# Sample cross-attention scores on TensorE from turned key tiles, and an earlier copy of the turned cross weights

### What does this kernel compute?

```python
def cross_attend(x, g_cross, w_mq, w_mo, mk, mv):
    q = (rms_norm(x, g_cross) @ w_mq).reshape(B, T, MEM_HEADS, MEM_DH)
    s = jnp.einsum('bqhd,bkhd->bhqk', q, mk).astype(jnp.float32) * (MEM_DH ** -0.5)
    p = jax.nn.softmax(s, axis=-1)
    o = jnp.einsum('bhqk,bkhd->bqhd', p, mv.astype(jnp.float32)).reshape(B, T, D)
    return o.astype(w_mo.dtype) @ w_mo
...
hp = hp + cross_attend(hp, g_cross[l], w_mq[l], w_mo[l], mk, mv)                    # prompt: one shared memory
hs = hs + cross_attend(hs, g_cross[l], w_mq[l], w_mo[l], cache_mem_k[l], cache_mem_v[l])  # sample: a cache of its own each
```

### Which lines change?

TensorE turns the key tiles (8 transposes for each of 16 half tiles), ScalarE copies them out of PSUM, and TensorE multiplies them with the query's columns, one column at a time, into PSUM; ScalarE copies all scores out at the end. VectorE keeps its dot products. A key slot is free after its transposes. Second, ScalarE copies a block's turned cross weights ahead of the next block's exponentials.

```diff
+        MEMKT = [at("t", 1024 * i, 1024) for i in range(2)]
...  (SyncE)
-  sp.wait_ge(*((s["tile_used_dve"], DB * GRP + bb + 1) if before == "mk" else (s["cpv_done"], bb + 1)))
+  sp.wait_ge(*((s["mk_turned"], NMEM * bb + NMEM) if before == "mk" else (s["cpv_done"], bb + 1)))
...  (ScalarE)
                 for st in prompt + [prompt[-1] + 1]:
+                    if st > prompt[0]:
+                        q = st - 1
+                        act.wait_ge(s["ce_turned"], q + 1)
+                        if q >= 2:
+                            act.wait_ge(s["co_ready"], q - 1)
+                        act.copy(CET[q % 2], PS[:, 4:6, :].rearrange("p a c -> p (a c)")).then_inc(s["ceT_ready"], 1)
                     if st in prompt:
                         act.wait_ge(s["cmax_ready"], st + 1)
...
                         last.then_inc(s["cexp_done"], 1)
-                    if st > prompt[0]:
-                        q = st - 1
-                        act.wait_ge(s["ce_turned"], q + 1)
-                        if q >= 2:
-                            act.wait_ge(s["co_ready"], q - 1)
-                        act.copy(CET[q % 2], PS[:, 4:6, :].rearrange("p a c -> p (a c)")).then_inc(s["ceT_ready"], 1)
...
-                    for b in range(DB):
-                        expert_step(g, ("mk", b))
+                    for n in range(DB * NMEM):
+                        act.wait_ge(s["mk_turned"], n + 1)
+                        if n >= 2:
+                            act.wait_ge(s["mk_scored"], n - 1)
+                        act.copy(MEMKT[n % 2], turn_banks(n)).then_inc(s["mk_copied"], 1)
+                    act.wait_ge(s["mk_scored"], DB * NMEM)
+                    act.copy(CS, PS[:, 4, 0:DB * NMEM * H]).then_inc(s["mk_copied"], 1)
                     act.wait_ge(s["cs_scored"], 1)
...  (VectorE)
                     for b in range(DB):
-                        mtile_arrived(dve, b)
-                        dve.wait_ge(s["cqb_ready"], b + 1)
-                        t = SLOT[b % 2].rearrange("p (j x) -> p j x", j=NMEM)
-                        q = PS[:, 2 * (b % 2):2 * (b % 2) + 2, :].rearrange("p a c -> p (a c)")
-                        link(tt(t, t, q.unsqueeze(1).broadcast_to([P, NMEM, D]), ALU.mult))
-                        dve.tensor_reduce(CS4[:, b], SLOT[b % 2].rearrange("p (j h d) -> p j h d", j=NMEM, h=H), AX.X, ALU.add
-                                          ).then_inc(s["tile_used_dve"], 1)
                         expert_step(g, ("mk", b))
-                    dve.wait_ge(s["tile_used_dve"], DB * GRP + DB)
+                    dve.wait_ge(s["mk_copied"], DB * NMEM + 1)
...  (TensorE)
                     pe.wait_ge(s["co_taken"], NBLK)
-                    for b in range(DB):
-                        if b >= 2:
-                            pe.wait_ge(s["tile_used_dve"], DB * GRP + b - 1)
-                        for i in range(2):
-                            last = pe.matmul(PS[:, 2 * (b % 2) + i, :], sel[0:DB, b, :], QR[0:DB, SMP, 512 * i:512 * i + 512],
-                                             start=True, stop=True)
-                        last.then_inc(s["cqb_ready"], 1)
-                        expert_step(g, ("mk", b))
+                    def mem_scores(n):
+                        pe.wait_ge(s["mk_copied"], n + 1)
+                        b = n // NMEM
+                        for h in range(H):
+                            for k in range(2):
+                                last = pe.matmul(PS[:, 4, H * n + h:H * n + h + 1], MEMKT[n % 2][:, P * (2 * h + k):P * (2 * h + k) + P],
+                                                 XT[:, 2 * h + k, SEQ + b:SEQ + b + 1], start=(k == 0), stop=(k == 1))
+                        last.then_inc(s["mk_scored"], 1)
+                    for n in range(DB * NMEM):
+                        b, j = n // NMEM, n % NMEM
+                        mtile_arrived(pe, b)
+                        if n >= 2:
+                            pe.wait_ge(s["mk_copied"], n - 1)
+                        for k in range(KD):
+                            o = D * j + P * k
+                            last = pe.transpose(turn_banks(n)[:, P * k:P * k + P], SLOT[b % 2][:, o:o + P], ident)
+                        last.then_inc(s["mk_turned"], 1)
+                        if n:
+                            mem_scores(n - 1)
+                    mem_scores(DB * NMEM - 1)
```

More of the change, by code:

```diff
@@ L281 @@
         hrstd_done mix_ready x_again done_stored final_ready mkr_loaded mkr_turned mkT_done mv_loaded cs_ready
-        cmax_ready cexp_done ce_turned ceT_ready co_ready co_taken cqb_ready cs_scored ccolmax_turned
-        cmaxbc_ready csexp_done cesum_ready cz_ready ccoef_ready cpv_done com_ready crow_ready sk_loaded
+        cmax_ready cexp_done ce_turned ceT_ready co_ready co_taken mk_turned cs_scored ccolmax_turned
+        cmaxbc_ready csexp_done cesum_ready cz_ready ccoef_ready mk_copied mk_scored cpv_done com_ready crow_ready sk_loaded
         sk_turned skT_done rqp_ready rqp_taken rs_ready rs_taken xb_ready gelu_done weight_ready y_ready u_used
```

### Where does the old version spend its time?

The page is one execution under the profiler, slowest core; times in us unless marked ns, Lnnn a source line. Parts: engine busy times, 40 slices in busy tenths (PEclk is TensorE's granted clock), DMA queues, the critical chain, the costliest instruction groups (busy, mean ns, idle before and its releaser), DMA issues.

```text
span 2165.4 us, 17784 instructions
## 1 busy us (share of the span) xinstructions
PE 1454.9 (67%) x6236; PEld 649.0 (30%) x6236; DVE 1341.7 (62%) x2863; ACT 206.0 (10%) x465; POOL 1081.7 (50%) x1126
## 2 busy tenths in 40 slices
PE   6989999888523429999343599992007993005998
PEld 3434455335511214433220134650002220001222
DVE  3888853443898865611789721777999906994101
ACT  3113400011000000011100001110000000000000
POOL 1521102210146656555544445567777777776773
PEclk9999999899766659999655799996558997557999
DMA  7888415985689989999989989999999999999997
GB/s 283 318 310 309 171 66 202 353 309 174 243 337 401 406 350 394 404 363 348 407 335 356 353 330 344 387 358 409 409 409 409 409 409 410 410 411 409 409 409 300
DMA packets 219129, 748.24 MB, mean 346 GB/s; under 512 B 20400, under 2 KB 25264, under 8 KB 208672
## 3 DMA queue, kind: packets, MB, share of 16 engines
q0 software_dynamic: 160368, 616.91, 73.0%
q1 hardware_dynamic: 50480, 121.24, 15.2%
q10 hardware_dynamic: 8192, 8.95, 1.2%
HBM read 736.98 MB, written 10.04 MB: 345 GB/s over the span
## 4 chain that ended last, share of the span: by engine, by line
PE 43%; DMA 23%; DVE 14%; POOL 10%; issue 7%; ACT 1%; SPq 0%; DVEq 0%; ACTq 0%; POOLq 0%
PE ps L1920 18%; DMA arena<-in_peer_u,arena 13%; PE ps L1704 12%; POOL arena L656 10%; DVE arena L1344 7%; DMA arena<-in_peer_v,arena 6%; PE ps L2105 4%; DVE arena L1007 4%; DMA arena<-in_cache_diff_k,arena 2%; PE ps L1808 1%; PE ps L2095 1%; DMA arena<-in_cache_diff_v,arena 1%; PE ps L2118 1%; DMA arena<-in_consts 1%; PE ps L1661 1%
## 5 line engine op out<-in xcount | busy, mean ns | idle before, releaser
L656 POOL DMA_INDIRECT arena<-in_peer_u,arena x520 | 488.1, 939 | 382.0 <-DVE arena L1344 214.5
L1344 DVE CUSTOM_DVE_ANT_0 arena<-arena,ps 128x1024 f32<-128x1024 f32 x512 | 610.6, 1218 | 60.9 <-DMA arena<-in_peer_u,arena 44.9
L656 POOL DMA_INDIRECT arena<-in_peer_v,arena x520 | 495.1, 952 | 283.0 <-PE ps L1920 151.5
L1920 PE MATMUL ps<-arena 128*32 128x512 f32 x2048 | 556.5, 603 | 11.3 <-DMA arena<-in_peer_v,arena 5.8
L1704 PE MATMUL ps<-arena 128*128 128x512 f32 x896 | 413.0, 616 | 7.8 <-ACT arena L709 7.8
L1920 PEld LDWEIGHTS ps<-arena 128*32 128x32 f32 x2048 | 151.5, 110 | 382.1 <-issue 282.2
L1704 PEld LDWEIGHTS ps<-arena 128*128 128x128 f32 x896 | 172.3, 197 | 228.8 <-issue 218.4
L1007 DVE TENSOR_TENSOR arena<-arena 128x256 f32<-128x256 f32 (+11 forms) x299 | 189.1, 667 | 32.4 <-DMA arena<-bias_lines 11.2
L1911 PE MATMUL ps<-arena 128*128 128x128 f32 x4 | 1.5, 374 | 290.7 <-DVE arena L1007 290.7
L1007 DVE TENSOR_TENSOR arena<-arena,ps 128x512 f32<-128x512 f32 (+6 forms) x59 | 48.9, 831 | 224.2 <-PE ps L1704 86.9
L650 POOL DMA_INDIRECT arena<-in_cache_diff_v,arena x32 | 31.2, 975 | 206.3 <-PE ps L1808 183.7
(11 more groups left out here) (231 smaller groups left out, 1206.5 us busy)
## 6 DMA issues: line engine op xcount, KB each, us to landing
arena<-in_w_pq SPq DMA_DIRECT2D x12, 2048.0 KB, 18.1
arena<-in_w_in SPq DMA_DIRECT2D x7, 2048.0 KB, 12.1
arena<-in_w_out SPq DMA_DIRECT2D x6, 2048.0 KB, 14.5
arena<-in_w_mq SPq DMA_DIRECT2D x6, 2048.0 KB, 17.9
arena<-in_w_mo SPq DMA_DIRECT2D x6, 2048.0 KB, 19.6
arena<-in_peer_u,arena POOLq DMA_INDIRECT x520, 10.8
arena<-in_peer_v,arena POOLq DMA_INDIRECT x520, 14.1
arena<-in_cache_mem_k SPq DMA_DIRECT2D x8, 1024.0 KB, 6.9
```

The costliest lines, as they stand in the source:

```text
L656: return pool.indirect_dma_start(slot, None, table[0], bass.IndirectOffsetOnAxis(idx.bitcast(U32), 0))
L1344: dve.tensor_tensor_reduce(row, row, x_copy(b), 1.0, 0.0, ALU.mult, ALU.add, DOTS[:, k:k + 1]).then_inc(s["u_used"], 1)
L1920: last = pe.matmul(PS[32 * j:32 * j + 32, 6 + half, :], window(n, i, j), row[:, 512 * half:512 * half + 512], start=(n == 0 and i == 0), s ...
```

### What were the times without the change?

| | before |
|---|---|
| median of 3 runs (lowest to highest) | 2168.11 us (2166.53 to 2170.78) |
| the profiled execution's own time, its span | 2167.25 us, 2165.4 us |
| busy, TensorE / weight loads / VectorE / ScalarE / GpSimd | 1454.9 / 649.0 / 1341.7 / 206.0 / 1081.7 us |
| mean granted TensorE clock | 0.831 of full |
| moved by DMA, mean | 748.24 MB, 346 GB/s |
| chain that ended last, by engine | PE 43%, DMA 23%, DVE 14%, POOL 10%, issue 7%, ACT 1% |

### Did it help?

Change in run time: -0.84%.

| | before | after |
|---|---|---|
| median (lowest to highest), 5 runs each | 2169.61 us (2166.53 to 2175.54) | 2151.75 us (2149.22 to 2161.4) |
| ratio, 95% interval | | 0.9916 [0.9895, 0.9936] |
| profiled execution: time, span | 2167.25 us, 2165.4 us | 2149.22 us, 2147.4 us |
| busy, TensorE / VectorE / ScalarE | 1454.9 / 1341.7 / 206.0 us | 1500.9 / 1308.8 / 222.6 us |
| mean granted TensorE clock | 0.831 | 0.839 |

The kernel became 17.9 us faster, by the ratio 0.6 to 1.1%. TensorE works 46 us more and VectorE 33 us less, but neither number is the gain. The share of the transfers in the chain rose from 23 to 29%, at the cost of TensorE and VectorE (2 points each).

A forecast was written before the change was run, and what follows sets the result against it. VectorE was taken to pace the key stage, with transfers binding next. About 10 us from the stage plus 8 from the moved copy and a little more made 20, or 8 at low clock; 14 was taken: 2154 us, range 2143 to 2167.

The forecast's parts named there:

- VectorE paces the stage: Key-score stage, 1118 to 1200 us: VectorE busy 81.72 of 82 us; the change takes 36.5 us of its work away.
- the transfers are the next bound: Same stage: 30.1 MB at 417 GB/s take 72 us, so about 10 us can go, not 36.
- The moved copy gives 5 to 8 us: Ahead of the stage: VectorE's 9.45 us wait for block 2's product goes, but transfers give back only part of it.
- At a low clock the scores end late and only 8 us remain: Key-score stage: with TensorE at its lower clock, scores end late while row slots stand full; about 8 us gain remains.
- 14 as the middle: Whole kernel: 14 us forecast gain, giving 2154 us, with about 20 us for a rising clock and 8 for a low one.
- the 89 reckoned: TensorE's score work in the stage near the lower clock: 16 half tiles x 5.54 = 89 us; about half at the upper.
- The two durations added up to 5.54 us: TensorE per half tile: eight turns, 1.97 us, and eight one-column products, 3.57 us, both from stretches after idle time.
- 20 us for a rising clock: Whole kernel, TensorE's clock rising: 10 + 8 and a little more from fuller transfers, about 20 us gained.
- The copies out of PSUM overlap the products: Key-score stage: ScalarE's 1.02 us copies of the turned half tiles overlap TensorE's products.
- the strongest way to a slower kernel: Key-score stage: TensorE stays at lower clock and waits out every copy, 105 us, about 2182 us total; chance of slower 0.11.
- The gain carries to the end: Behind the stage: the softmax chain is unchanged and the rest of the kernel follows it, so the gain stays.

### Why was the prediction right?

The kernel was forecast at 2154 us, 14 us faster, and measured 2151.75 us, 17.9 us faster (ratio 0.9916 [0.9895, 0.9936]). The main cause, in one sentence: VectorE's 36.5 us of key products in a stage that it alone paced were replaced by TensorE work beside it, so that the expert rows and key tiles came at 412 in place of 370 GB/s and the stage took 81.7 in place of 93.0 us; and an earlier copy took away a 9.45 us wait of VectorE ahead of it. Below, the stage runs from TensorE's first work on the sample's scores to the maximum over them, and the stretch from VectorE's score maximum of block 3 to the same end; over the stretch the change gained 21.0 us, from one trace of each kernel.

- **VectorE paces the stage, and the transfers are the next bound, so about 10 us go and not 36.** Right, and the size too: with the scores on TensorE alone the stretch fell by 11.8 us and the kernel from 2172.75 to 2161.8 us. With half of the key bytes left out (beside half of TensorE's score products) the stage fell from 81.7 to 74.7 us, and the kernel from 2151.64 to 2145.97 us, while with only half of the products left out the stage stayed at 81.7 us: the bytes set its end.
- **The moved copy gives 5 to 8 us, because the transfers give back part of the 9.45.** The step that failed in size. With the copy moved alone the stretch fell by 9.5 us and the kernel from 2172.75 to 2163.92 us: in the traces nothing was given back. The transfers had no lead to win during the wait: GpSimd, with no free slot left, stood still for 11.61 us, and 220 GB/s moved where 410 did after the change. And no lead was needed: VectorE then ran 12 dot products back to back in 13.7 us, before the change (1093.9 to 1107.6 us) as after it (1085.5 to 1099.2 us), so the rows were there in both and the whole wait was lost time.
- **At a low clock the scores end late and only 8 us remain; hence 14 as the middle.** The clock stayed low, as feared: 0.50 from 1118 to 1182 us. But TensorE needed 77 us in place of the 89 reckoned. The two durations added up to 5.54 us were taken alone, each behind idle time and at a clock of 0.50; back to back at the same clock the half tiles came every 5.0 us, which makes about 7 of the 11 us (68.7 us from 1109.3 to 1178.0, where the sum reckons 75.6), and the first three, with a mean clock of 0.70, make the other 4. TensorE started 8.4 us earlier than TensorE's score work of before and was done 4 us before VectorE's last dot products. With half of its products left out it was done 21.7 us earlier and the kernel took 2151.64 us, the same. So the low clock cost nothing, and the sum of the two gains, 21 us at the end of the stage, was the better middle. That 14 came near 17.9 is in part luck: it lay between 20 us for a rising clock and 8 for a low one, and the clock that came was the one for which 8 were reckoned.
- **The copies out of PSUM overlap the products.** Right: the products show no idle time before them, so the strongest way to a slower kernel (105 us for the stage) did not come up.
- **The gain carries to the end.** Nearly: of the 21.0 us at the sample's score maximum, 18.0 are left in the span of the profiled executions. Of the missing 3, 1.2 us are a later arrival at block 3's maximum, ahead of the stretch; the other 1.8 are lost behind it, and no run isolated where. Single executions of one kernel differ by more than that (2166.53 to 2175.54 us before), so it may be no loss at all.

### What carries over to other kernels?

When an engine fills a stage, look at what share of their later peak rate the transfers already have in it: here 370 of about 415 GB/s, which limited the gain of freeing 36.5 us of VectorE to about 10 before anything was built (11 came). The engine that takes the work over may be nearly full and at half its clock, as long as it ends before the next bound; to know, shorten its work and see if the end moves. And search a stage in front of such a bound for waits caused by program order alone: moving one 1 us copy ahead of work that depends on a later step gave nearly half of the gain.

### What did the runs show of the hardware?

TensorE was busy in 60.04 of 64.00 us (1118 to 1182 us) with transposes and one-column products, each with a weight load of its own, and the granted clock was 0.50 throughout, the lower of its two levels, 1.2 GHz. A high busy share in the records didn't bring the upper level here. Only among the first three half tiles did the clock rise for a while: TensorE had stood idle for 5.64 us, the first turns ran at 0.50, and from 1103.9 to 1106.7 us the clock was 1.00. The windows and the timeline after:

```profile
1100.70:1102.30 1.60, 1.60 (x8) 1.60 (x9) 1.60 (x3) 0.00 (x0) 1.15 (x2) 0.50 1.03 410
1103.90:1106.70 2.80, 2.80 (x29) 2.80 (x27) 2.80 (x7) 1.01 (x1) 2.18 (x3) 1.00 1.03 410
```

```profile
1103.91 1.84 PE L2019 MATMUL ps<-arena 128*128 128x1 f32 x16
...
1105.61 1.07 PE L2030 MATMUL ps<-arena 128*128 128x128 f32 x8
```

At 1.00 both took 54 to 55% of the 3.41 and 1.95 us that the later ones took at 0.50, so here the turns and the one-column products with their weight loads took time nearly in proportion to the clock.

The Trainium skill's page "TensorE: Matmul & The Clock Gate", in its part 1 on the clock gate, names 1.2 GHz the idle and 2.4 GHz the busy state. The two levels agree with the trace (0.50 and 1.00); "busy", read as the profile's busy time, doesn't agree with this stretch, which was busy for 60.04 of 64.00 us at 0.50.
